# Later weight loads, ones set on chip, and constant matmuls in the wait of a layer norm

## The edit

Four weight chunks, not six, go ahead of the first shifted copies, and one each behind most stacks. The constants are cut in two: the masks (0.13 MB) are loaded after the tap columns, and four square matrices (0.26 MB) after the chunk behind the last stack. The matrix of ones is set by VectorE. GpSimd builds the second tile's diagonals after the first gate's mask. After the last sum of the layer norm TensorE does 11 matmuls of constants whose result nobody reads.

```diff
-N_CONST = 5 * P + QUARTER + WU
+N_EARLY = QUARTER + WU
+N_CONST = N_EARLY + 4 * P
...
-FIRST_CHUNKS = 6
-BEHIND_STACK = (2, 1, 2, 1, 1, 1, 0, 1)
+FIRST_CHUNKS = 4
+BEHIND_STACK = (1, 1, 1, 1, 1, 1, 0, 1)
+FILL_NORM = 11
...
@@ SyncE
-            sp.dma_start(CON[:], consts).then_inc(consts_landed, 16)
...
             sp.dma_start(DW[:], dw_rows).then_inc(taps_landed, 16)
+            sp.dma_start(CON[:, 0:N_EARLY], consts[:, 0:N_EARLY]).then_inc(consts_landed, 16)
...
                 for _ in range(BEHIND_STACK[m]):
                     chunk(c)
                     c += 1
+            sp.dma_start(CON[:, N_EARLY:N_CONST], consts[:, N_EARLY:N_CONST]).then_inc(turns_landed, 16)
             for c in range(c, CHUNKS):
                 chunk(c)
@@ TensorE
-                    pe.wait_ge(consts_landed, 16)
+                    pe.wait_ge(ones_ready, 1)
                     pe.wait_ge(sq_sum, 1)
                     pe.matmul(PS[7][:, 0:WU], ONES, SQ[:, 0, :], start=True, stop=True).then_inc(stat_mm, 1)
...
             pe.matmul(PS[7][:, 0:W], ONES, SQ[:, KT - 1, 0:W], start=False, stop=True).then_inc(var_mm, 1)
+
+            for _ in range(FILL_NORM):
+                pe.matmul(PS[4][:, 0:W], ONES, SQ[:, KT - 1, 0:W], start=True, stop=True)
...
+            pe.wait_ge(turns_landed, 16)
             pe.wait_ge(half_sum, HT)
@@ VectorE
+            dve.memset(ONES, 1.0).then_inc(ones_ready, 1)
@@ GpSimd
             diagonals(0)
-            diagonals(1)
...
-                if 1 <= m < KT - 1:
+                if m < KT - 1:
                     diagonals(m + 1)
```

More of the change, by code:

```diff
@@ L174, in build @@
         CON = sb("consts", [P, N_CONST])
-        ONES, IDENT, HEAD_ONES, TOK_ONES, TURN = (CON[:, n * P:(n + 1) * P] for n in range(5))
-        QUARTER_MASK = CON[:, 5 * P:5 * P + QUARTER]
-        U_MASK = CON[:, 5 * P + QUARTER:N_CONST]
+        ONES = sb("ones", [P, P])[:]
+        QUARTER_MASK = CON[:, 0:QUARTER]
+        U_MASK = CON[:, QUARTER:N_EARLY]
+        IDENT, HEAD_ONES, TOK_ONES, TURN = (CON[:, N_EARLY + n * P:N_EARLY + (n + 1) * P] for n in range(4))
         BQ = sb("b_q_rows", [P, WIDE // 2])
@@ L252, in build @@
                                                                  sem("taps_landed"), sem("bias_landed"))
+        turns_landed, ones_ready = sem("turns_landed"), sem("ones_ready")
         w_landed = [sem(f"w_landed{s}") for s in range(N_PLACES)]
@@ L1198 @@
     token = np.arange(P) % OWN
-    fixed = [np.ones((P, P)), np.eye(P), head[:, None] == head[None, :], token[:, None] == token[None, :],
-             (head[:, None] == head[None, :]) & (token[:, None] + token[None, :] == OWN - 1),
-             np.arange(P)[:, None] % QUARTER == np.arange(QUARTER)[None, :]]
+    early = [np.arange(P)[:, None] % QUARTER == np.arange(QUARTER)[None, :]]
+    turns = [np.eye(P), head[:, None] == head[None, :], token[:, None] == token[None, :],
+             (head[:, None] == head[None, :]) & (token[:, None] + token[None, :] == OWN - 1)]
     dist = np.arange(WINDOW)
@@ L1222 @@
         there = first - PAD + np.arange(WU) >= 0
-        consts = np.concatenate(fixed + [np.tile(there, (P, 1))], axis=1).astype(np.float32)
+        consts = np.concatenate(early + [np.tile(there, (P, 1))] + turns, axis=1).astype(np.float32)
         key_mask = np.tile(keys, (P, 1)).astype(np.float32)
```

## The computation

```python
def conformer_conv(x, norm_g, w_in, b_in, dw, dw_b, ln_g, ln_b, w_out, b_out):
    h = rms_norm(x, norm_g)
    a, gate = jnp.split(h @ w_in + b_in, 2, axis=-1)
    u = a * jax.nn.sigmoid(gate)
    u = causal_depthwise_conv(u, dw) + dw_b        # 31 taps, 1024 channels
    u = jax.nn.silu(layer_norm(u, ln_g, ln_b))
    return u @ w_out + b_out

x = x + conformer_conv(x, ...)
x = x + square(relu(rms_norm(x) @ w_up0)) @ w_down0      # 1024 -> 4096 -> 1024
x = x + swa_sink_attention(x, ...)                       # window 128, 16 heads
x = x + square(relu(rms_norm(x) @ w_up1)) @ w_down1
```

## The kernel as it stood

| what | value |
|---|---|
| measured time, median of 3 runs | 371.3 us (369.62 to 371.54) |
| the profiled execution's own time | 370.32 us |
| its span on the slowest core | 368.5 us |
| TensorE busy | 342.9 us, 93% |
| HBM read | 91.84 MB |
| taps of a later tile, 64 matmuls | 2.74 us |
| granted TensorE clock, 30 to 35 us and 35 to 40 us | 0.87 and 0.79 |
| granted TensorE clock, 90 to 100 us and 100 to 105 us | 0.76 and 0.80 |
| granted TensorE clock, 105 to 150 us | 1.00 |

### Profiler output for the unedited kernel

One profiled execution on the slowest core, in us unless ns is written; L12 is line 12 of the kernel. 1 busy time (PEld: TensorE's weight loads), 2 busy tenths in 40 slices (PEclk: granted clock), 3 DMA queues, 4 the chain that ended last, 5 costly groups with the idle time before them and its releaser, 6 DMA issues.

```text
span 368.5 us, 5849 instructions; the slowest of 8 cores (364.3 to 368.5 us)
## 1 busy us (share of the span) xinstructions
PE 342.9 (93%) x2412; PEld 280.3 (76%) x2412; DVE 163.6 (44%) x274; ACT 130.4 (35%) x221; POOL 81.1 (22%) x91
## 2 busy tenths in 40 slices
PE   1995999999599999999999999999999798999995
PEld 1994888886599999999999999999973543333331
DVE  2321111111855489888987775757126700010000
ACT  3210000007733466666666454545023521411000
POOL 0044233353500168543447000101020000000000
PEclk9998999999699999999999999999999999999999
DMA  7994979564386159999998559383999999999992
GB/s 202 295 353 117 325 202 294 167 165 133 146 256 253 64 167 306 327 341 348 260 327 307 197 173 335 126 338 116 288 317 340 345 347 343 350 341 343 348 338 94
DMA packets 19371, 96.12 MB, mean 261 GB/s; under 512 B 2272, under 2 KB 7696, under 8 KB 8592
## 3 DMA queue, kind: packets, MB, share of 16 engines
q1 hardware_dynamic: 13216, 90.91, 72.8%
q10 hardware_dynamic: 6096, 4.81, 5.6%
q0 software_dynamic: 32, 0.02, 0.0%
HBM read 91.84 MB, written 0.29 MB: 250 GB/s over the span
## 4 chain that ended last, share of the span: by engine, by line
PE 80%; DMA 6%; DVE 4%; POOL 3%; ACT 2%; ACTq 1%; issue 1%; SPq 1%; DVEq 0%; POOLq 0%
PE bank L408 28%; PE bank L419 18%; PE bank L386 15%; PE bank L410 12%; PE bank L431 4%; DMA tap_columns<-in_dw_rows 4%; DMA stack<-glu 2%; POOL diag L1062 2%; ACTq L327 1%; PE bank L578 1%; PE bank L622 1%; POOL conv L1097 1%; DVE probs L1019 1%; PE bank L596 1%; ACT w_hi L658 1%
## 5 line engine op out<-in xcount | busy, mean ns | idle before, releaser
L833 DVE TENSOR_TENSOR w_lo<-w_raw,w_hi 128x1024 fp32r<-128x1024 f32 x64 | 80.3, 1282 | 24.1 <-ACT w_hi L658 24.1
L408 PE MATMUL bank<-operand,w_hi 128*128 128x384 f32 x256 | 73.8, 362 | 0.0
L408 PE MATMUL bank<-hidden,w_hi 128*128 128x384 f32 x256 | 73.5, 360 | 0.0
L658 ACT ACTIVATE w_hi<-w_raw 128x2048 fp32r<-128x2048 f32 x32 | 61.1, 1910 | 17.3 <-PE bank L410 17.3
L410 PE MATMUL bank<-hidden,w_lo 128*128 128x192 f32 x256 | 64.3, 251 | 0.0
L410 PE MATMUL bank<-operand,w_lo 128*128 128x192 f32 x256 | 63.9, 250 | 0.0
L410 PEld LDWEIGHTS bank<-hidden,w_lo 128*128 128x128 f32 x256 | 49.0, 191 | 0.0
L410 PEld LDWEIGHTS bank<-operand,w_lo 128*128 128x128 f32 x256 | 48.8, 191 | 0.0
L408 PEld LDWEIGHTS bank<-hidden,w_hi 128*128 128x128 f32 x256 | 48.1, 188 | 0.0
L408 PEld LDWEIGHTS bank<-operand,w_hi 128*128 128x128 f32 x256 | 48.0, 187 | 0.0
L1112 POOL TENSOR_TENSOR hidden<-relu_squared,hidden 128x192 fp32r<-128x192 f32 x32 | 32.8, 1036 | 63.2 <-ACT hidden L715 63.2
(11 more groups left out here) (180 smaller groups left out, 361.6 us busy)
## 6 DMA issues: line engine op xcount, KB each, us to landing
w_raw<-in_w_all SPq DMA_DIRECT2D x63, 1024.0 KB, 9.6
w_raw_in_lo<-in_w_all SPq DMA_DIRECT2D x9, 1024.0 KB, 17.7
w_raw_in_hi<-in_w_all SPq DMA_DIRECT2D x8, 1024.0 KB, 16.1
w_raw_in_residual<-in_w_all SPq DMA_DIRECT2D x4, 1024.0 KB, 27.0
stack<-glu ACTq DMA_DIRECT2D x32, 110.0 KB, 4.6
w_raw_in_hi<-in_w_all SPq DMA_DIRECT2D x2, 512.0 KB, 8.1
residual<-in_x_t SPq DMA_DIRECT2D x2, 444.0 KB, 6.2
squares<-bias_scratch ACTq DMA_DIRECT2D x2, 384.0 KB, 7.8
```

The source lines that it names most:

```text
L408: pe.matmul(bank[:, 0:2 * W], wh[:, kk, js], operand.rearrange("p h t -> p (h t)"), start=start, stop=False)
L658: act.activation(hi_of(c)[:], raw(c)[:], ACT.Copy).then_inc(w_hi_done, 1)
L833: ins = dve.tensor_tensor(out=lo_of(c)[:, cols], in0=raw(c)[:, cols], in1=hi_of(c)[:, cols].bitcast(F32), op=ALU.subtract)
```

## On the chip

New time over old: 1.0268, so slower.

The changed kernel takes 381.24 us (median of 4 runs, 380.33 to 381.89), the kernel before 371.42 us in the same comparison: a ratio of 1.0268, with a 95% interval of 1.0222 to 1.0313. That is 9.8 us slower. The profiled span of the slowest core grew from 368.5 to 379.6 us. The slowest core was core 0 before and is core 4 after; both show the same picture in both kernels, apart from when their first load lands.

What follows compares the result with a forecast made beforehand. Ahead of the norm TensorE was taken as the bound, except waiting for first copies; then late chunks 12 and 13 delay the norm. 371.3 + 6.7 (later mean row) - 1.7 (warmer clock) = 376.3; predicted 376 us, range 371 to 381.

Steps and rivals of the forecast that it cites:

- The main cause: Layer norm: ScalarE splits chunks 12 and 13 between squares, now requested behind stack 7; mean row 6.7 us later, at 98.7.
- The size: Whole kernel: 371.3 us plus 6.7 for the later mean row, less 1.7 for the warm clock, gives 376.3 us.
- how long the queued loads take: Behind stack 7: 4.46 MB at 340 to 350 GB/s needs 13 us plus about 1.5 us of start.
- The gain at the front: Ahead of the norm: everything up to the last stack comes 6 us earlier.
- 1.55 us of slow taps: First taps: 4.29 us at a dropped clock instead of 2.74; most of the 1.55 us would be saved.
- a diagonal less: GpSimd ahead of the first copies: the change takes 1.9 us of diagonals out.
- 0.3 MB less ahead of the taps: Loads before the first taps: about 0.3 MB less to land, worth 1 us.
- the later loads: First shifted copies: 2 MB less of loads before them, taking 2 us off their landing.
- The split and square behind the load: Layer norm after chunk 13 lands: a split of 1.90 us and a square of 0.3 precede the mean row.
- the sum for the clock: Output product, 128 matmuls of 23.59 us: fills warm the clock and return half of about 3.5 us, 1.7 us.
- the other side: Whole kernel: front gains 8 us, chunks at 400 GB/s, all 3.5 us returned: 370.5 us; 12% faster, 10% within 0.5%.

## Review

### Why the prediction was wrong in its size

**The main cause was named, and it holds.** The kernel became slower because ScalarE splits MLP chunks 12 and 13 between the squares of the layer norm, and the change asks for those chunks only behind the last stack. ScalarE sat idle 15.33 us for chunk 12, and the norm's mean row moved from 92.03 to 104.55 us. Moving only the two splits behind the norm, with every load as late, took the time from 381.2 to 369.9 us (the kernel before: 371.4); asking for the two chunks behind stack 5 gave 370.7; the new load numbers alone, put into the kernel before, gave 380.7.

**The size was not.** The forecast was 376 us, 5.0 over its base; measured were 381.24, 9.8 over. It set the mean row 6.7 us later; it came 12.5 later. Two terms make the difference of 5.8: the queued loads took 4.5 us longer than was reckoned, and the last stack landed 1.4 us later (at 83.44, where the forecast had it at 88 less 6; before, it landed at 87.2, not 88).

**The step that failed most: how long the queued loads take.** The prediction let 4.46 MB (chunk 10, the square matrices, 11, 12 and 13) run at 340 to 350 GB/s, the rate of full slices late in the kernel, with 1.5 us of start: 14.5 us from the last stack to chunk 13. On the slowest core it took 19.0 us (83.44 to 102.46), and about 5.0 MB moved in it, some 260 GB/s. Two things were left out. The larger is the rate: with chunk 14 held back until chunk 13 was split, so that nothing was queued behind, the 4.46 MB still took 17.1 us on that run's slowest core, 261 GB/s. That is 2.6 of the 4.5 us. The smaller is the loads asked for right behind, chunks 14 and 15, of which some 0.5 MB moved before chunk 13 was in: at most 1.9 us, and over the eight cores holding them back moved the median landing only from 17.5 to 17.2 us behind the stack. It gave nothing in the end, 380.9 us. On the slowest core of that run chunk 12, with two splits and three squares behind it, then set the end of the squares.

The trace of before had the sharing in it: its tap columns had about 3.5 MB ahead of them in the queue, and by their landing at 19.3 us the core had moved about 4.9 MB, by its stretches of 200 and 315 GB/s. The Trainium skill, in "DMA: Bandwidth & Descriptors", section "Queues, rings and completion order", says that completion is "not FIFO per issuing engine". Behind the last stack of the changed kernel the loads landed in the order of their requests on every core, so that is not shown here; what is shown is that a transfer asked for later was under way before an earlier one was in.

Cores differ as well. In the changed kernel the time from the last stack to chunk 13 was 15.3 to 16.6 us on cores 1, 3, 5 and 7, whose last stack landed at 81.0 to 81.4 us, and 18.5 to 19.4 on the other four (82.8 to 83.4). The mean row came at 98.7 to 100.1 us on the first four, not far from the forecast 98.7, and at 103.4 to 104.6 on the others, which set the time. Why the rate stays near 260 GB/s on the slowest core, and why it differs between cores, is open.

**The gain at the front was sized without its start.** The prediction let everything up to the last stack come 6 us earlier. From the first product to the first taps it did: 26.3 us before on core 0 (7.76 to 34.08), 22.0 after on core 4 (10.43 to 32.46), and 1.55 us of slow taps saved, 5.8 us together. But TensorE started 2.7 us later on the core that is slowest now. Before, the first load landed between 7.8 and 10.7 us by core, and the wait for the stack hid that: core 4 started 1.9 us after core 0 and had its taps at the same time, 33.9 and 34.1. With that wait gone a late first load stays late: in the changed kernel the cores whose first load landed at 8.3 to 9.2 us had spans of 373.3 to 375.0 us, those at 9.7 to 10.4 had 378.1 to 379.6, as the queued loads took longer there too. The last stack's taps came 3.6 us sooner (87.25 to 83.6), not 6.

**Some wrong parts were credited.** In the prediction a diagonal less, 0.3 MB less ahead of the taps and the later loads each had a share of the 6 us. The kernel before had its first taps at 31.8 to 35.0 us by core, the same kernel with only the new load numbers at 29.8 to 31.9, and the changed kernel at 29.8 to 32.4. The later loads carry the gain; the diagonal and the ones on chip show no gain of their own.

**The split and square behind the load were sized right; the sum for the clock came out near by luck.** The mean row began 2.1 us after chunk 13 landed (2.2 forecast). The fills were said to bridge no idle time and to bring 1.7 us by a warmer clock. From the mean row to the end of the output product it was 28.1 us before and 26.7 after, 1.4 less; without the fills the kernel took 382.7 us, 1.5 more. But the prediction took half of 3.5 us of slow clock. There were 2.6 us of it: the product took 23.3 us before and takes 20.7 at full clock. All of that came back, and 1.2 us of it went to the fills, which ran over the wait. Neither part was in the prediction, and their difference lies near its 1.7 by luck. The idle time of 15.8 us ahead of the last sums had the clock at 0.50, so the 11 matmuls took 5.16 us where they take 3.74 at full clock (measured where the two chunks come in time), and ended about 1.3 us after their data was ready, at 109.2. The Trainium skill, in "TensorE: Matmul & The Clock Gate", section "What's actually happening", calls throttled the default state that activity releases; the stretches agree, with 0.50 from 100 to 105 us, behind the idle time, 0.66 in the next, with the fills, and 1.00 from 110 us.

**What the other side would have needed.** The forecast's fastest case had the chunks land at 400 GB/s and the front gain 8 us. On the slowest core they came at some 260 GB/s, and the last taps 3.6 us sooner; the full clock came back whole, less the 1.2 us by which the fills ran over.

### What to carry to other kernels

Before a load is moved back, look for every engine that waits for it in program order, not only the one that needs its data: here a split for the next stage stood ahead of a square on the critical path. For the time until a load in a burst is in, take the rate of a burst (260 GB/s here) and not that of a steady stretch (340 to 350), reckon with some bytes of what is asked for behind it, and look at every core (15.3 to 19.4 us here). When a wait is removed, ask what it was hiding: here the spread of the first load over the cores, and then, where the loads came back behind the stacks, the copies that compete with them.

### What the runs showed that was not expected

- Small copies can take far longer than their size says beside weight loads, and it matters only where their reader has caught up. In the kernel before, one 110 KB copy took 14.6 us to land on core 0, and TensorE did not wait for it. With two loads behind four of the stacks and the two MLP chunks in time, one took 15.0 us on core 5, and TensorE waited there twice for a stack (1.61 and 2.96 us). Four cores of that run had spans of 360.4 to 361.4 us, core 5 had 368.0, and the metric knows only that one. In the changed kernel the longest on core 4 took 10.3 us.
- Constant matmuls in a wait of 4.5 us shorten the product behind it by 1.7 to 2.9 us by core, even where TensorE has hardly waited before. In the whole time that is about 1.8 us (ratios 1.0052 without, 1.0004 with them, of overlapping intervals). Begun at a clock of 0.50 they take 5.16 us in place of 3.74, and can outlast the wait they should fill.
